# Clearing most semaphores of two long stages on GpSimd, inside the stage

**Trace summary.** The page is one execution under the profiler, slowest core; times in us unless marked ns, Lnnn a source line. Parts: engine busy times, 40 slices in busy tenths (PEclk is TensorE's granted clock), DMA queues, the critical chain, the costliest instruction groups (busy, mean ns, idle before and its releaser), DMA issues. The chain is left out here.

```text
span 2690.0 us, 29318 instructions
## 1 busy us (share of the span) xinstructions
PE 2279.1 (85%) x12064; PEld 1577.6 (59%) x12064; DVE 821.1 (31%) x1566; ACT 394.3 (15%) x859; POOL 6.1 (0%) x11
## 2 busy tenths in 40 slices
PE   8999877666665556566999999999999999999998
PEld 5786732111111111112788886788888888678887
DVE  5753631000010000001543276431033515753001
ACT  3203110000000000001200145210010004431000
POOL 0000000000000000000000000000000000000000
PEclk9999888887888888887999999999999999999999
DMA  9544689999999999999985321186458733106430
GB/s 384 221 171 168 272 362 427 426 428 428 428 427 428 428 429 427 427 428 425 369 304 214 120 82 63 42 349 245 148 219 306 289 132 118 63 1 246 147 123 16
DMA packets 74907, 721.62 MB, mean 268 GB/s; under 512 B 8624, under 2 KB 11696, under 8 KB 13232
## 3 DMA queue, kind: packets, MB, share of 16 engines
q1 hardware_dynamic: 74800, 720.09, 66.3%
HBM read 719.01 MB, written 1.05 MB: 268 GB/s over the span
## 5 line engine op out<-in xcount | busy, mean ns | idle before, releaser
L1623 PE MATMUL bank<-pool 128*128 128x256 f32 x2720 | 596.6, 381 | 6.2 <-ACT pool L1550 6.2
L1623 PEld LDWEIGHTS bank<-pool 128*128 128x128 f32 x2720 | 516.7, 191 | 82.0 <-issue 12.3
L1214 PE MATMUL bank<-pool,moe_x_cur 128*32 128x512 f32 x1792 | 272.7, 743 | 156.8 <-DMA pool<-in_w_expert 156.8
L1655 PE MATMUL bank<-trunk_proj,pool 128*128 128x256 f32 x1408 | 306.4, 379 | 0.0
L1655 PEld LDWEIGHTS bank<-trunk_proj,pool 128*128 128x128 f32 x1408 | 266.6, 190 | 36.6 <-issue 0.8
L1214 PEld LDWEIGHTS bank<-pool,moe_x_cur 128*32 128x32 f32 x1792 | 55.2, 123 | 360.9 <-DMA pool<-in_w_expert 254.8
L1229 PE MATMUL bank<-pool,moe_hidT 128*32 128x512 f32 x896 | 149.3, 801 | 92.1 <-DMA pool<-in_w_expert 89.3
L1381 DVE TENSOR_TENSOR moe_hid<-bank,moe_silu 128x512 f32<-128x512 f32 x16 | 11.1, 691 | 449.5 <-ACT moe_silu L1337 449.5
L1842 PE MATMUL bank<-pool 128*128 128x256 f32 x672 | 148.1, 380 | 0.0
L1229 PEld LDWEIGHTS bank<-pool,moe_hidT 128*32 128x32 f32 x896 | 28.5, 130 | 203.6 <-DMA pool<-in_w_expert 143.5
L1842 PEld LDWEIGHTS bank<-pool 128*128 128x128 f32 x672 | 127.3, 190 | 19.9 <-issue 2.6
(11 more groups left out here) (588 smaller groups left out, 2134.2 us busy)
## 6 DMA issues: line engine op xcount, KB each, us to landing
pool<-in_w_expert SPq DMA_DIRECT2D x168, 2048.0 KB, 35.7
pool<-in_w_ff SPq DMA_DIRECT2D x132, 1024.0 KB, 6.9
pool<-in_w_ada SPq DMA_DIRECT2D x66, 1024.0 KB, 6.9
moe_more<-in_w_expert SPq DMA_DIRECT2D x23, 2048.0 KB, 35.4
pool<-in_w_in SPq DMA_DIRECT2D x40, 1024.0 KB, 4.8
pool<-in_w_mod SPq DMA_DIRECT2D x24, 1024.0 KB, 7.3
pool<-in_w_out SPq DMA_DIRECT2D x10, 1024.0 KB, 9.9
pool<-in_small SPq DMA_DIRECT2D x2, 2560.0 KB, 13.2
```

The costliest lines, as they stand in the source:

```text
L1214: mm = pe.matmul(ps[b][quarter[g], :], x_cur[:, u], w[:, b, g], start=u == 0, stop=u == up_panels - 1)
L1623: mm = pe.matmul(self.ps[p % 3][:, j * T:(j + 1) * T], w[:, j * KD + k], self.hT[:, k], start=k == 0, stop=k == KD - 1)
L1655: mm = pe.matmul(self.ps[3 + q % 2][:, 0:T], w, x[:, k], start=k == 0, stop=k == nk - 1)
```

**Starting point.**

- time, median of 3 runs: 2690.33 us (2690.12 to 2693.38)
- profiled execution, its own time: 2691.83 us
- its span: 2690.0 us
- TensorE matmuls (PE): 2279.1 us busy, 85%
- VectorE (DVE): 821.1 us, 31%
- ScalarE (ACT): 394.3 us, 15%
- GpSimd (POOL): 6.1 us, 0%, 11 instructions
- mean granted TensorE clock: 0.927

**Reference program.**

```python
for l in range(DEPTH_2):          # 2
    mod = cond @ w_ada[l] + b_ada[l]
    sh1, sc1, g1, sh2, sc2, g2, sh3, sc3, g3 = jnp.split(mod, N_MOD, axis=-1)
    h = modulate_2(rms_norm_2(x), sh1, sc1)
    x = x + 0.5 * g1[:, None, :] * swiglu(h, w_ff1_in[l], w_ff1_out[l])
    h = modulate_2(rms_norm_2(x), sh2, sc2)
    z = h @ w_in[l]
    z_a, z_b, z_c = split_cols(z, [RWKV_COLS, MLA_COLS, RET_COLS])
    o_a = rwkv7_mixer(z_a, ...)
    o_b = mla_mixer(z_b, ...)
    o_c = retention_mixer(z_c, ...)
    mixed = jnp.concatenate([o_a, o_b, o_c], axis=-1) @ w_out[l]
    x = x + g2[:, None, :] * mixed
    h = modulate_2(rms_norm_2(x), sh3, sc3)
    x = x + 0.5 * g3[:, None, :] * swiglu(h, w_ff2_in[l], w_ff2_out[l])
return rms_norm_2(x) * final_norm_g

def head_norm(t, eps):            # in o_a and o_c
    mu = jnp.mean(tf, axis=-1, keepdims=True)
    var = jnp.mean(jnp.square(tf - mu), axis=-1, keepdims=True)
    return (tf - mu) * lax.rsqrt(var + eps)
```

**Modification.** GpSimd gets a part in the mixers' program of both layers. It waits until the retention's root is taken and until the four loads of the output projection's weights have landed, and then clears every semaphore of the stage but ten, which are still in use or still to be used. Those ten are left to the block at the stage's exit. Loads' semaphores (`loaded`) belong to an outer stage and are only waited for.

```diff
@@ class Stage
+    def clear_early(self, pool, keep):
+        for s in self.sems:
+            if s not in keep:
+                pool.sem_clear(s)
+        self.sems = list(keep)
@@ class Mixers
             ve.tensor_tensor(rwkv_mix, y, bonus, ADD)
 
-        self.sync, self.tensor, self.scalar, self.vector = sync, tensor, scalar, vector
+        def gpsimd(pool):
+
+            pool.wait_ge(rooted, 1)
+            for s in loaded:
+                pool.wait_ge(s, 16 * l + 16)
+            st.clear_early(pool, (meaned, centred, squared, summed, rooted, read, y_by_act, y_by_dve, ret_done, chain))
+
+        self.sync, self.tensor, self.scalar, self.vector, self.gpsimd = sync, tensor, scalar, vector, gpsimd
@@ stage first_layer, and the same in stage between
                 @block.gpsimd
                 def _(pool):
                     enter.gpsimd(pool)
+                    mixed.gpsimd(pool)
```

**Outcome.** The edit hardly moved the run time (-0.43%).

| | before | after |
|---|---|---|
| time, median | 2690.58 us (2690.12 to 2693.38) | 2677.57 us (2676.57 to 2681.7) |
| profiled execution, its own time | 2691.83 us | 2676.57 us |
| its span | 2690.0 us | 2674.8 us |

These are medians of five executions of each kernel. The ratio is 0.9957, with a 95% interval of 0.9945 to 0.9969: 8 to 15 us less. The forecast was 2685.5 us (2683.4 to 2688.6).

A forecast was written before the change was run, and what follows sets the result against it. TensorE's wait for the semaphore-clearing block was taken to be on the path at both exits; 2.3 and 2.7 us less, 5.0 together, with a few tenths taken off for GpSimd's row and the floor, gave 2685.5 us (2683.4 to 2688.6).

The forecast's parts named there:

- a gain of over 0.2%: Whole kernel: faster by more than 0.2% (5.4 us), chance 0.42; within it 0.52, slower 0.06.
- Where the gain lies: The change acts at the two trunk-layer exits, where TensorE idles 3.7 and 4.1 us waiting for the semaphore-clearing block.
- The length of the exits: With ten semaphores left, the two exits cost 1.3 to 1.5 us: 2.3 and 2.7 us less, 5.0 together.
- a floor of 1.1 to 1.4 us: At a stage's exit: 1.1 to 1.4 us for the barriers, on top of which the clears come.
- a price of 0.09 to 0.12 us per clear of each engine: At a stage's exit: about 0.09 to 0.12 us per clear of each engine, taken from smaller stages' waits.
- Nothing else leaves the path: Beyond the two exits' waits nothing is saved; the weights' first load starts sooner by as much, its wait already small.
- The row on GpSimd: 119 and 129 added clears inside the layers; at 0.1 us each they need 12 to 13 of 16 us and fit.
- feared 0.2 us per clear: GpSimd's clears at 0.2 us or more: row of 24 to 26 us, each exit held 8 to 10, about 2702 us.

**Why the prediction was wrong.**

I forecast 2685.5 us, from 5.0 us less waiting at the two exits, and gave 0.42 to a gain of over 0.2%. The kernel took 2677.57 us, and all of the interval (8 to 15 us less) is such a gain.

**Where the gain lies: right.** I put the change's effect at the two exits and nowhere else. A kernel that clears early on GpSimd and everything again at the exits took 1.0002 times as long as the one before (0.9993 to 1.0012).

**The length of the exits: right in kind, a little short.** I read a floor of 1.1 to 1.4 us, the wait that is left without any clear, from the exits of smaller stages, and a price of 0.09 to 0.12 us per clear of each engine, and so forecast exits of 1.3 to 1.5 us and 5.0 us of gain. They are 0.86 and 1.10 us, and the idle fell by 5.86 us. The price is that of TensorE's queue, which issues a clear every 0.12 us while the others need 0.06 to 0.09. With 2, 11 and 26 clears for TensorE (the changed kernel, the one with 46 more semaphores left to each exit, the one before) the first exit idles 0.86, 1.94 and 3.72 us: by my estimate 0.62 us and 0.12 per clear. At the second exit it is 1.10, 1.94 and 4.10 us with 2, 11 and 28, which that line fits less well, and why 2 clears cost 0.24 us more there is open. The waits that I took the floor from, 2.37 us behind project_in and 1.33 behind attention, held something else too: in both stages ScalarE still worked when TensorE had ended, until 226.38 us against 225.97, and until 256.86 against 256.40. Without these 0.41 and 0.46 us they are 1.96 and 0.87, close to the 1.94 and 0.86 of the first exit with as many clears. With only TensorE's clears put back into the changed kernel, and two left on each other engine, the exits were 3.72 and 4.10 us again and the time 1.0009 times that of before (0.9999 to 1.0018): TensorE's share is what the exit waited for.

**"Nothing else leaves the path": wrong, and it is this step that failed.** This was the step that put everything but the wait at nothing: the sum ended at the first matmul behind the exit. Before, the granted clock of TensorE fell while it stood idle there (mean 0.86 in the first gap, 0.80 in the second), and was 0.50 in the next 4 us, so that the first four matmul instructions took 2.04 us and not 1.10. After, the gaps are 0.86 and 1.10 us and the clock stays 1.00. From the first matmul behind the exit to the first of the feed-forward panels it is 17.37 us in place of 20.19 and 19.90: 5.35 us, nearly as much again as the 5.86 of the gaps. Both marks were in the trace of before, in the clock and in the durations: four matmul instructions behind the exit took 2.04 us, where eight of the same shape ahead of it took 1.89. I had looked at the start of the row and not at its length. That idleness is the cause, and not the clears or the weights' loads that start behind them, is shown by two kernels that kept all clears at the exits and gave TensorE matmuls to do meanwhile (among its own clears in one, in their place in the other): their exits were longer than before, 6.0 to 6.9 us, and what stands behind took 17.36 or 17.37 us at all four. In time they came out about as before (ratios 1.000 and 0.9994), as the added matmuls lengthened the exits by 5.5 and 4.2 us, about what the clock gave back. With nothing given back the ratios would have been 1.002 and 1.0016, outside the intervals of both (to 1.001 and 1.0004). The Trainium skill says of this, in "TensorE: Matmul & The Clock Gate" (Part 1: The HAM clock gate), that "the default state is throttled, and activity releases the throttle", with the two levels 1.2 and 2.4 GHz; the trace agrees, with a granted clock of 0.50 behind the idle exits and 1.00 elsewhere around them.

**The row on GpSimd: right that it fits, its cost too high.** I gave the 119 clears that GpSimd makes inside the first layer 12 to 13 us of the 16 there are. They took 8.7 us, 0.074 each, and ended 7.3 us before the end of the layer's last matmul. The feared 0.2 us per clear, which would have held the exits up, did not come.

**The sum.** The main cause of the measured 13 us (8 to 15 by the interval) is that TensorE has 24 and 26 clears fewer at the two exits: 5.9 us less idleness and 5.3 us less work at half clock, 11.2 us in the profiled pair. The range ended at 2683.4 us because it was drawn around the first of the two alone. The size of the clock's share is read from the traces; the times show that it is there and not how large it is. What the medians differ by beyond 11.2 us is within the interval and within what the other stages scatter by.

**What to carry to other kernels.**

Where an engine stands idle between two dense stretches, read the lengths and the granted clock of the matmuls behind the gap as well as the gap: here a gap of 3.7 us cost 6.5. Ask which queue is the slow one before sharing housekeeping out evenly: 26 clears cost 3.0 us on TensorE and 1.4 to 2.1 on the others. And work of this kind can be taken off a barrier at no cost that these runs could tell by an engine that is idle inside the stage, once what it touches is no longer used.

**What the runs showed of the hardware that was not expected.**

- The granted clock fell even behind an idle stretch of 1.94 us (1.00 in it, 0.59 and 0.57 in the 4 us behind, at the two exits), and did not around 0.86 and 1.10 us. Of the expectations put down beforehand, the one that it would stay up at 1.9 us missed. Nor is one short wait by itself the measure: between the two exits of the kernel before it fell to 0.50 for 6.8 us (from 2343.3 us) where no wait of TensorE in the 13 us ahead was longer than 1.02 us.
- What a fall costs depends on the case: 2.82 and 2.53 us behind gaps of 3.72 and 4.10, 1.69 and 1.68 behind 1.94, 1.46 and 1.44 behind 3.13 and 3.33. It doesn't go with the length of the gap. Nor did chance move it in these executions: in three kernels with the same gaps of 3.72 and 4.10 us it was 2.82, 2.89 and 2.85 at the first exit and 2.53, 2.56 and 2.53 at the second. In the Trainium skill, "TensorE: Matmul & The Clock Gate" (Part 1: The HAM clock gate) says that the clock's monitor is free-running and is not reset when a kernel starts; costs that don't follow the gap are in keeping with that, but no run here tests it.
- A semaphore clear has a price by engine: 0.12 us on TensorE, 0.06 to 0.09 on the others. TensorE's doesn't change with what the others do: it is 0.12 us with 129 clears in the exit or with 34. TensorE's instruction is shown as 56 ns long, less than half of the time from one to the next.
